# Softmax scaling moved from GpSimd to VectorE and ScalarE, and the bias flip moved to a later stage

## The diff under test

Wide pairs: ScalarE scales the second head in place (an activation Copy with a scale per partition), VectorE the first. Other pairs: VectorE scales both heads. VectorE does it after the reciprocal of a pair and ahead of the next pair's maximum; ScalarE ahead of the next pair's exponentials. GpSimd keeps the mask additions. The load of the bias values moves to GpSimd's stage 2. The four flips and their copies move to the first four units of stage 2's last column block, one each, through one PSUM bank.

```diff
+        def normals_before(i):
+            return sum(1 if u.wide else 2 for u in pairs[:i])
...
             for i in range(6):
                 ada((0, i))
-                if i == 3:
-                    pe.wait_ge(bias_loaded, 16 * ROWS)
-                    for b in range(B_H // 2):
-                        last = mm(bank(b)[:, 0:2 * BSPAN], CONST[:, C_FLIP:C_FLIP + P], RAW[:, 2 * b * BSPAN:2 * (b + 1) * BSPAN],
-                                  start=True, stop=True)
-                    last.then_inc(bias_flipped, 1)
...
+                if c == 4 and t < B_H // 2:
+                    if t:
+                        pe.wait_ge(bias_turned, t)
+                    else:
+                        pe.wait_ge(bias_loaded, 16 * ROWS)
+                    mm(bank(6)[:, 0:2 * BSPAN], CONST[:, C_FLIP:C_FLIP + P], RAW[:, 2 * t * BSPAN:2 * (t + 1) * BSPAN],
+                       start=True, stop=True).then_inc(bias_flipped, 1)
...
-                    pe.wait_ge(att.normal, 2 * j + (1 if u.n > 2 * P and f == 0 else 2))
+                    pe.wait_ge(att.normal, normals_before(j) + (1 if u.wide or (u.n > 2 * P and f == 0) else 2))
+                    if u.wide and f:
+                        pe.wait_ge(att.normal_act, sum(w.wide for w in pairs[:j + 1]))
...
+                    dve.wait_ge(att.inverse, i)
+                    for x in range(1 if pairs[j].wide else 2):
+                        pr = PROB[j % 2][x][:, 0:pairs[j].n]
+                        v.tensor_scalar(pr, pr, SM[:, 8 + 2 * (j % 2) + x:9 + 2 * (j % 2) + x], None, ALU.mult).then_inc(att.normal, 1)
...
             for i in range(len(pairs) + 2):
+                if 1 <= i <= len(pairs) and pairs[i - 1].wide:
+                    j = i - 1
+                    pr = PROB[j % 2][1][:, 0:pairs[j].n]
+                    act.wait_ge(att.inverse, i)
+                    a(pr, pr, ACT.Copy, scale=SM[:, 9 + 2 * (j % 2):10 + 2 * (j % 2)]).then_inc(att.normal_act, 1)
...
             pool.drain().then_inc(bias_masked, 1)
-            for i, u in enumerate(pairs):
-                pool.wait_ge(att.inverse, i + 1)
-                for x in range(2):
-                    pr = PROB[i % 2][x][:, 0:u.n]
-                    g.tensor_scalar(pr, pr, SM[:, 8 + 2 * (i % 2) + x:9 + 2 * (i % 2) + x], None, ALU.mult).then_inc(att.normal, 1)
```

More of the change, by code:

```diff
@@ L263, in build @@
                     "turned", "evac")
-        att = group("att", "scores", "biased", "negmax", "probs", "inverse", "normal", "turned", "evac_act",
+        att = group("att", "scores", "biased", "negmax", "probs", "inverse", "normal", "normal_act", "turned", "evac_act",
                     "evac_dve", "mixed", "evac_mix")
@@ L1263, in _ @@
                 ada((0, i))
[L1264 to L1267, removed]
             dve.wait_ge(small_loaded, POOL_CONSTS)
@@ L1281, in _ @@
                     v.engine_nop().then_inc(prj.scaled, 1)
+                    if t < B_H // 2:
+                        dve.wait_ge(bias_flipped, t + 1)
+                        v.tensor_copy(RAW[:, 2 * t * BSPAN:2 * (t + 1) * BSPAN], bank(6)[:, 0:2 * BSPAN]).then_inc(bias_turned, 1)
                     ada((2, u))
@@ L1926, in _ @@
             pool.dma_start(GKW[32:48, :], A["gla_gk_w_b"][0]).then_inc(small_loaded, 16)
[L1928 to L1932, removed]
             def store_rows(l, tiles):
@@ L1999, in _ @@
             end(pool, "pool")
-            for n in (1, 2):
-                begin(pool, "pool", n)
-                end(pool, "pool")
+            begin(pool, "pool", 1)
+            end(pool, "pool")
+            begin(pool, "pool", 2)
+            pool.wait_ge(bias_copied, 48)
+            for r in range(ROWS):
+                src = bass.AP(RPB.tensor, 96 + r * DC - NA_COLS // 2, [[1, NA_COLS], [DR * DC, B_H], [1, BSPAN]])
+                pool.dma_start(RAW[r * NA_COLS:(r + 1) * NA_COLS, :].rearrange("p (h n) -> p h n", h=B_H), src
+                               ).then_inc(bias_loaded, 16)
+            end(pool, "pool")
             begin(pool, "pool", 3)
```

## The computation

```python
def gqa_softmax(q, k, v):                      # 8 heads "a", 2 key heads; and all context queries
    s = jnp.einsum('btkgd,bskd->bkgts', qg, k).astype(jnp.float32) * (dh ** -0.5)
    p = jax.nn.softmax(s, axis=-1).astype(v.dtype)
    o = jnp.einsum('bkgts,bskd->btkgd', p, v)

def neighbourhood_attention(q, k, v, k_ctx, v_ctx, rpb):   # 8 heads "b", latent queries
    ...
    s_win = jnp.einsum('bwhd,biwjhd->bhwij', q_r, k_win) * scale + bias   # bias gathered from rpb
    s_ctx = jnp.einsum('bwhd,blhd->bhwl', q_r, k_ctx) * scale
    p = jax.nn.softmax(jnp.concatenate([s_win, s_ctx], axis=-1), axis=-1)
    ...
```

## Baseline

| what | value |
|---|---|
| time, median of 3 runs | 2410.62 us (2408.08 to 2417.15) |
| the profiled execution | 2408.76 us, span 2406.9 us |
| busy over the span | TensorE 85%, VectorE 43%, ScalarE 36%, GpSimd 16% |
| granted clock of TensorE, mean | 0.928 |
| 280 to 320 us: TensorE, VectorE, ScalarE, GpSimd busy | 32.67, 6.58, 9.73, 9.16 us |
| 320 to 360 us: the same | 29.60, 15.23, 12.45, 24.52 us |
| 320 to 560 us: TensorE busy | 191.1 of 240 us |
| first scores of attention | at 310.7 us |

### Profiler output for the unedited kernel

One profiled execution on the slowest core, in us unless ns is written; L12 is line 12 of the kernel. 1 busy time (PEld: TensorE's weight loads), 2 busy tenths in 40 slices (PEclk: granted clock), 3 DMA queues, 4 the chain that ended last, 5 costly groups with the idle time before them and its releaser, 6 DMA issues. The chain is left out here.

```text
span 2406.9 us, 24408 instructions
## 1 busy us (share of the span) xinstructions
PE 2049.5 (85%) x8692; PEld 1126.0 (47%) x8692; DVE 1029.3 (43%) x1630; ACT 854.9 (36%) x1399; POOL 376.7 (16%) x328
## 2 busy tenths in 40 slices
PE   4899977788986999999999599968788788877786
PEld 1444545555464676677666254434445322222222
DVE  0542124442247999999998203134532311111011
ACT  1212123453025888888886305211211100000000
POOL 2000055563000122222231000010000000000000
PEclk8999989998968999999999899989897898999998
DMA  9123212144046999999995321000024799999997
GB/s 316 56 105 130 97 36 71 56 120 175 0 182 244 366 375 380 373 367 388 368 373 211 129 70 35 0 0 1 0 105 182 282 403 403 402 408 407 410 410 288
DMA packets 79505, 525.15 MB, mean 218 GB/s; under 512 B 7025, under 2 KB 8080, under 8 KB 54864
## 3 DMA queue, kind: packets, MB, share of 16 engines
q1 hardware_dynamic: 66976, 486.55, 51.7%
q0 software_dynamic: 10960, 36.86, 5.6%
q10 hardware_dynamic: 1504, 0.86, 0.1%
HBM read 503.28 MB, written 20.99 MB: 218 GB/s over the span
## 5 line engine op out<-in xcount | busy, mean ns | idle before, releaser
L1191 DVE TENSOR_TENSOR WSPLIT<-RING,WSPLIT 128x1024 fp32r<-128x1024 f32 x384 | 448.6, 1218 | 37.5 <-ACT WSPLIT L1582 36.1
L1582 ACT ACTIVATE WSPLIT<-RING 128x1024 fp32r<-128x1024 f32 x384 | 399.1, 1061 | 98.8 <-PE PS L668 88.5
L668 PE MATMUL PS<-WSPLIT,XSPLIT 128*96 128x512 f32 x1536 | 367.3, 396 | 7.7 <-issue 4.4
L718 PE MATMUL PS<-RING,XR 128*64 128x512 f32 x1024 | 255.6, 652 | 75.9 <-DMA RING<-in_moe_w_gate 37.4
L668 PEld LDWEIGHTS PS<-WSPLIT,XSPLIT 128*96 128x96 f32 x1536 | 245.9, 163 | 116.6 <-DVE WSPLIT L1191 9.8
L811 PE MATMUL PS<-RING,UT 128*128 128x512 f32 (+1 forms) x480 | 192.8, 556 | 3.7 <-issue 1.9
L668 PE MATMUL PS<-WSPLIT,HSPLIT 128*96 128x512 f32 x768 | 186.4, 399 | 4.4 <-DVE WSPLIT L1191 4.3
L718 PEld LDWEIGHTS PS<-RING,XR 128*64 128x64 f32 x1024 | 75.1, 148 | 245.4 <-issue 134.2
L2018 POOL TENSOR_SCALAR XR<-XR,STAT 128x768 f32<-128x768 f32 (+2 forms) x96 | 149.0, 1566 | 106.8 <-DVE STAT L1340 106.2
L668 PEld LDWEIGHTS PS<-WSPLIT,HSPLIT 128*96 128x96 f32 x768 | 124.1, 163 | 63.9 <-DVE WSPLIT L1191 7.0
L1244 DVE TENSOR_TENSOR XR<-XR,PS 128x512 f32<-128x512 f32 x16 | 11.0, 687 | 318.3 <-PE PS L718 318.3
(11 more groups left out here) (235 smaller groups left out, 2230.4 us busy)
## 6 DMA issues: line engine op xcount, KB each, us to landing
RING<-in_moe_w_gate SPq DMA_DIRECT2D x64, 2048.0 KB, 12.8
RING<-in_moe_w_up SPq DMA_DIRECT2D x64, 2048.0 KB, 13.4
RING<-in_moe_w_down SPq DMA_DIRECT2D x64, 2048.0 KB, 10.6
RING<-in_ada_w SPq DMA_DIRECT2D x24, 2048.0 KB, 9.4
RING<-in_gla_w_in SPq DMA_DIRECT2D x6, 2048.0 KB, 8.4
RING<-in_attn_w_in SPq DMA_DIRECT2D x4, 2048.0 KB, 14.5
xhat<-XR POOLq DMA_DIRECT2D x10, 512.0 KB, 16.9
RING<-in_gla_w_out SPq DMA_DIRECT2D x2, 2048.0 KB, 10.2
```

Of the source, the lines that this page charges most:

```text
L668: last = mm(bank(out + nn)[0:NPAD, :], X[:, x_part, kk, :], w[:, w_part, nn * BW:(nn + 1) * BW], start=(kk == 0 and x_part + w_part == 0), ...
L718: last = mm(o.rearrange("p (x k) -> p x k", k=4), X, w.rearrange("p (x k) -> p x k", k=KD)[:, :, 4 * nn:4 * nn + 4], start=(kk == 0), stop ...
L1191: v.tensor_tensor(w[:, 1], RING[:, sl, k * D:(k + 1) * D], w[:, 0].bitcast(F32), ALU.subtract).then_inc(slot_free[sl] if k == 3 else s.low, 1)
L1582: a(WSPLIT[:, buffer_of(e, i), 0], RING[:, sl, k * D:(k + 1) * D], ACT.Copy).then_inc(s.high, 1)
```

## A guess before measuring

Attention was taken as bound by no full engine but by a loop through GpSimd's scalings. 39.0 us of waits gone, less 6.5 us of new waits, less 3.6 us of flips, gave 29 us off: 2381 us, range 2366 to 2397.

## On the chip

Run time went down by 1.7%.

The kernel takes 2369.78 us (median of 4 runs, 2364.9 to 2372.88) against 2409.35 us before (median of 4 runs, 2406.51 to 2417.15). The ratio is 0.9829, 95% interval 0.98 to 0.9858: 1.7% faster. The profiled executions have spans of 2406.9 us and 2367.7 us, 39.2 us apart.

| stretch | before | after | difference |
|---|---|---|---|
| start to the first norm transposes | 61.6 | 57.8 | -3.8 |
| norm and input projection, to the first scores | 249.1 | 250.0 | +0.9 |
| attention, heads "a" (wide pairs) | 148.8 | 125.5 | -23.3 |
| attention, heads "b" (near pairs) | 121.9 | 111.8 | -10.1 |
| output projection and router, to the first expert matmul | 163.2 | 158.5 | -4.7 |

A forecast was written before the change was run, and what follows sets the result against it.

The forecast's parts named there:

- The main cause: First layer's attention: GpSimd's scaling delay sits inside the loop; a wide pair takes 6.0 us, 4.4 us of it two scalings.
- The hold-up at the start: Start of attention: 16 mask additions on GpSimd, 10.4 us busy, hold up the first scaling, within the 39.0 us of waits.
- The cost of the scalings in their new place: Attention: with scalings on VectorE and ScalarE, 6 to 7 us of new waits for the softmax chain come.
- the feared way to no gain: Attention: near pairs about 1 us longer each, wide pairs gain only 1 us; with the flip about 2414 us.
- 39.0 us of waits go, 6.5 us come: Attention: TensorE's 39.0 us of waits for GpSimd all go, and 6.5 us of softmax chain waits replace them.
- The bias flips: Projection's last column block: the flips moved there make it 3.6 us longer, since TensorE is full.
- ScalarE's squares hide the early flip: Modulation stage: ScalarE's squares hide the flip's 3.6 us of TensorE there, so moving it away gives nothing back.
- The later stages simply start sooner: Stages behind attention: they wait for attention and start sooner, with no gain of their own in the sum.

## Afterwards

### Why the prediction was right, and where its steps failed

The forecast was 2381 us, faster by 29 us, from one sum: 39.0 us of TensorE's waits for GpSimd go, 6.5 us of waits come for the scalings in their new place, and 3.6 us for the bias flips in a full stage. The time was 2369.8 us, in the range of 2366 to 2397 and 11 us below the forecast. Set term by term beside the two profiles, which lie 39.2 us apart: attention gave 33.4 us where 32.5 were forecast, the start and the projection together gave 2.9 us where they were to cost 3.6, the output projection and router gave 4.7 us that the change did not cause, and the rest took 1.8 us back.

**The main cause, right.** Attention was held by a loop through GpSimd, and moving the scaling off it gave the gain. The loop was: reciprocal, two scalings of 2.2 us one after the other for a wide pair, transposes, copy out, next reciprocal. TensorE's transposes waited 39.0 us in all for the scaled probabilities. With the scaling moved alone, and the bias load and flips put back, attention fell from 270.7 to 237.5 us and the kernel took 2371.1 us against 2406.0 (ratio 0.9847, interval 0.9802 to 0.9892). The full change gives 237.3 us in attention. In the timelines a wide pair went from 6.0 to 4.6 us between reciprocals, because its two scalings now take 0.62 us on VectorE beside 0.94 us on ScalarE while TensorE makes the next scores. The Trainium skill, in "GPSIMD Engine Reference", section "8. Key points", says VectorE is structurally about twice as fast for elementwise work; here the gap is wider, 2206 ns against 638 ns for 128x768, and the measurement decides.

**The hold-up at the start was a small part of the 39.0 us.** The forecast counted in it, without a size, that the 16 mask additions on GpSimd hold up the first scaling. With them spread behind the first 16 scalings, attention fell by only 4.7 us in the one run, and 36.3 us of waits for GpSimd stayed. The price was paid pair by pair.

**The cost of the scalings in their new place, right in size but only in part a wait.** The forecast was 6 to 7 us of new waits. In one run without any scaling attention takes 230.7 us, 6.6 us less than after the change. Of these only 2.5 us are idle time of TensorE; the other 4.1 us are busy time of the same matmuls, at a granted clock of 0.98 in place of 0.95. All of it lies in the half with the near pairs, where VectorE scales both heads ahead of the next bias addition and maximum. The wide pairs pay nothing: 125.6 against 125.5 us for their half. The scalings themselves took a little longer than forecast, 638 ns against 500 to 600 for 768 keys and 484 against 350 to 450 for 512. Giving VectorE the second head of wide pairs too makes their half only 1.5 us longer. So the feared way to no gain, near pairs 1 us longer each, did not come: their half fell from 121.9 to 111.8 us.

**The step "39.0 us of waits go, 6.5 us come", near in its result by luck.** It makes 32.5 us, and attention gave 33.4, but of other parts. Taking a wait away does not give it all back. TensorE's idle time in attention fell by 20.3 us, from 62.9 to 42.6 us, not by 32.5: behind the wait for GpSimd lay waits for VectorE's and ScalarE's copies out of PSUM (12.0 us at the transposes where it was 3.0, and 18.9 us at the product with V where it was 9.5). Without any scaling TensorE still idles 40.1 us, so most of these waits are not the scalings' doing. The other 13.1 us came from a term the forecast did not have: the same 1648 matmuls were busy for 194.7 us in place of 207.8 us. The granted clock was 0.95 of full speed in place of 0.91, a mean over stretches at its two levels, 1.2 and 2.4 GHz. That the clock counts was shown by filling TensorE's waits with useless transposes while GpSimd kept the scaling: the clock in attention rose from 0.91 to 0.95, the other matmuls' groups fell from 222.1 to 210.6 us, attention fell by 5.8 us (one profile of each) and the kernel by 8.5 us (ratio 0.9966, interval 0.9952 to 0.998). The Trainium skill, in "TensorE: Matmul & The Clock Gate", section "What's actually happening", says that the throttled state is the default and that activity releases it; by that rule the trace agrees, as the clock rose both where waits vanished and where they were filled. How much of the 13.1 us lies on the path is not settled; 5.8 us is what the filled kernel shows for the same mean clock, net of what the filler itself may cost. Which part of attention's 33.4 us the clock made is open as well.

**The bias flips, right in size, while the step "ScalarE's squares hide the early flip" missed what the load did.** The forecast put the flips at 3.6 us in the projection. Four kernels with late flips all take 250.0 us from norm to scores, four with early flips 246.7 to 249.1 us, 249.1 in the kernel before, at a granted clock of 0.98. At the same clock of 0.99 the flips cost 3.3 us (246.7 us with the scaling alone); between the profiles of before and after only 0.9 us show. But the forecast gave the move of the load no effect. The squares of stage 0 did not wait for the flips, which in the kernel before ended at 47.0 us; they waited for the input until 48.2 us, and its load was issued behind the modulation weights, while 8 bias transfers of 124.5 KB each, 1 MB in all, ran beside them. The timeline of the kernel before, with the transfers' issue and the first square:

```profile
0.74 25.41 SPq L456 DMA_DIRECT2D RING<-in_ada_w  x4
...
12.30 4.30 POOL L1931 DMA_DIRECT2D RING<-rpb_scratch  x8
...
26.20 5.29 SPq L502 DMA_DIRECT2D H<-in_x  x1
...
48.24 1.06 ACT L1654 ACTIVATE XR<-H 128x1024 f32<-128x1024 f32 x1 [4.33 <-DMA H<-in_ctx]
```

The same in the kernel after:

```profile
0.76 21.26 SPq L459 DMA_DIRECT2D RING<-in_ada_w  x4
...
22.06 5.89 SPq L505 DMA_DIRECT2D H<-in_x  x1
...
44.50 1.06 ACT L1663 ACTIVATE XR<-H 128x1024 f32<-128x1024 f32 x1 [7.40 <-DMA H<-in_ctx]
```

Four kernels with the early load begin the squares at 48.2 to 50.0 us, four with the late one at 42.7 to 44.5 us. That the bias transfers delay the weights and the input is read from this order and from the move of the load; no run moved the load without the flips. Against the 3.3 us of the flips little is left: with the bias moved alone the kernel took 2401.0 us against 2406.0, ratio 0.9982, interval 0.9959 to 1.0006, not told from nothing.

**"The later stages simply start sooner", nearly right.** The forecast gave the stages behind attention no gain of their own. The stretch of output projection and router took 163.2 us in the profile of before and 158.5 us after. That is no gain of the change: with the bias move alone, with the masks spread out and with the filler, all three with GpSimd's scaling, it took 159.3, 158.9 and 158.3 us. The one profile of before has some 4 us there that the others lack, at a granted clock of 0.80 against their 0.83, so part of the 39.2 us between the two profiles is chance.

### What to carry to other kernels

Where an engine that is far from full does two operations one after the other between a reciprocal and the transposes that need it, price the loop by its latency, not by the engine's busy share: GpSimd was busy 16% of the span, 159 of the 271 us in attention, and taking it out of the loop gave 33 us. Before crediting a removed wait in full, ask which waits it covers and whether TensorE's clock will change with its idle time; here of the 39.0 us of waits only 20.3 us of idle time went, while 13.1 us of busy time went too. The other waits that came, for copies out of PSUM, were there even without any scaling. Look also at what small transfers at the start run beside: moving 1 MB of them to a later stage let the first squares begin 3.7 to 5.6 us sooner here.

### What the runs showed of the hardware

- Useless transposes in TensorE's waits, 28.3 us of them, made the kernel 8.5 us faster (0.3%): granted clock in attention 0.91 to 0.95.
- VectorE's scaling was slower while GpSimd made its mask additions (307.94 to 318.71 us). The first one in the timeline of the kernel after took 0.90 us for 128x768 and the later ones 0.62 us; the next two, of 128x256, took 1.13 us together and the later ones 0.35 us each. ScalarE's, issued at the same moment, took 0.94 us, as it did later.

```profile
313.95 0.94 ACT L1726 ACTIVATE XR<-XR,STAT 128x768 f32<-128x768 f32 x1 [0.23 <-DVE STAT L1345]
313.95 0.90 DVE L1350 TENSOR_SCALAR XR<-XR,STAT 128x768 f32<-128x768 f32 x1
...
317.73 1.13 DVE L1350 TENSOR_SCALAR XR<-XR,STAT 128x256 f32<-128x256 f32 x2
...
322.92 0.62 DVE L1350 TENSOR_SCALAR XR<-XR,STAT 128x768 f32<-128x768 f32 x1
```

This agrees with what the Trainium skill says in "GPSIMD Engine Reference", section "8. Key points", that GpSimd shares its SBUF interfaces with VectorE.
